# Gathered token rows laid on every second (or fourth) partition, with column picks in the copies that turn them

## The chip, the cores and the metric

One NeuronCore of a Trainium2 chip runs the whole program. The metric is the device time of one launch in microseconds (us); the number given for the kernel before is the median of three runs.

## The reference, cut to what matters

The program computes two transformer blocks on 512 tokens of width 1024, all in float32. The part that matters here is the mixture of experts of the first block: 32 experts, each token goes to its best 4.

```python
def _moe(h, w_router, b_router, w_up, b_up, w_down, b_down):
    logits = (xf @ w_router) + b_router
    top_val, top_idx = lax.top_k(logits, TOP_K)          # 4 of 32 experts
    gates = jax.nn.softmax(top_val, axis=-1)
    ...
    xs = xf[row_tok]                                     # the token rows of each expert
    ...
    def expert_block(args):
        xb, e = args
        hu = xb @ w_up[e] + b_up[e]                      # 1024 -> 2048
        x_glu = jnp.minimum(hu[:, :D_FF], SWIGLU_LIMIT)
        x_lin = jnp.clip(hu[:, D_FF:], -SWIGLU_LIMIT, SWIGLU_LIMIT)
        act = x_glu * jax.nn.sigmoid(SWIGLU_ALPHA * x_glu) * (x_lin + 1.0)
        return act @ w_down[e] + b_down[e]               # 1024 -> 1024
    ...
    out = jax.ops.segment_sum(ys * row_gate, row_tok)
```

The weights of one expert are 8 MB for the first product and 4 MB for the second.

## The kernel before, in words

The experts are sorted by how many tokens they got. `UNITS` (L32) fixes how many units of 32 rows each rank of that order gets: 6, 5, three times 4, nine times 3, thirteen times 2, four times 1, and none for the last. `RANKS` (L37) fixes the order in which the 31 ranks with units are worked on; each is one *pass* `i`. From pass 14 on, passes of 2 and of 3 units mostly alternate. Two units make a *quad* of up to 64 rows (`quads`, L1640). A quad that is not full has entries in its index list that point past the last token; they are skipped.

**Weights.** SyncE's queue (`moe_sp`, L1700) loads for each pass four pieces of 2 MB of the up weights and two of the down weights into a ring of six slots. Every piece covers all 128 partitions with 16 KB each. A load waits until TensorE has freed its slot (`load`, L163 to L167).

**Token rows.** GpSimd (`moe_gather`, L1743) gathers the rows of pass `i + 4` with one indirect DMA per quad, 4 KB a row, while pass `i` is worked on; four buffers `xg` hold them. The first quad goes to partitions 0 to 63 of a buffer, the second to 64 to 127, a third to a buffer of its own, `xg_rest`. The same queue scatters the results of a pass to memory (L1790), after a wait for VectorE's `y_ready`.

**Turning.** The products need the rows turned, so that the 1024 features lie along the partitions. TensorE does it (`turn_x`, L1821) with 128-column transposes of `tile[0:n]` into PSUM banks 6 and 7, and ScalarE copies the bank to `xgT` (`x_out`, L1970; the copy is recorded at L1975). `x_runs` (L1644) says how many rows `n` a transpose takes and how many of the eight feature blocks share one bank (`ks`): 64 rows and 8 blocks, so one piece per pass, for 1 and 2 units; 96 or 128 rows and 4 blocks, so two pieces, for 3 and 4 units; above that, 128 rows and the rest.

**The order on TensorE** (L1912 to L1924) is written out by hand: `up(i)` (L1834, matmuls at L1853, bias at L1857), `turn_x(i + 1)`, `down(i - 1)` (L1872, matmuls at L1891 and L1899, bias at L1894 and L1905), `turn_act(i)` (L1863, transposes at L1869). `up(i)` waits for the copies of its rows, `down` and `up` for the landing of their weights. After a transpose piece `m` TensorE may go on to piece `m + 1` as soon as piece `m - 1` has been copied.

**The order on ScalarE** (L1979 to L1990): the sigmoids of pass `i`, the copies of the turned rows of pass `i + 1`, the copies of the turned activations of pass `i`.

Later in the program the second block loads other weights. Two of these loads are used below for comparison: `rnn_w_out` (L2838), whose destination is partitions 0 to 95 for one DMA and 96 to 127 for the next, and the MLP weights, which cover all 128 partitions.

Of the kernel before, what the change touches and what calls it, by code (L numbers as in the profile page):

```python
# [14 lines left out]
P = 128  # L15
# [13 lines left out]
UNIT = 32  # L29


UNITS = (6, 5) + (4,) * 3 + (3,) * 9 + (2,) * 13 + (1,) * 4 + (0,)  # L32
# [4 lines left out]
RANKS = (14, 15, 0, 27, 28, 16, 1, 29, 17, 2, 30, 3, 18, 4, 19, 5, 20, 6, 21, 7, 22, 8, 23, 9, 24, 10, 25, 11, 12, 26, 13)  # L37
# [72 lines left out]
def build(nc, A, out, dbg=None):  # L110
# [3 lines left out]
    def S(name):  # L114
        if name not in sems:
            sems[name] = ctx.enter_context(nc.semaphore(name))
        return sems[name]

    with ctx:
# [28 lines left out]
        ps = ctx.enter_context(nc.psum_tensor("ps", [P, 8, CH], F32))  # L148
# [1460 lines left out]
        xg = [work[:, c:c + D] for c in (11264, 5120, 7168, 0)]  # L1609
        xg_rest = work[0:64, 6144:7168]  # L1610
        xgT = [flatT[:, j * 1536:(j + 1) * 1536].rearrange("p (k n) -> p k n", k=KT) for j in range(2)]
# [28 lines left out]
        def quads(i):  # L1640

            return [(q, min(UNITS[RANKS[i]] - 2 * q, 2), QBASE[RANKS[i]] + q) for q in range(QUADS[RANKS[i]])]

        def x_runs(i):  # L1644

            n = max(UNITS[RANKS[i]], 2) * UNIT
            if n <= 64:
                return [(xg[i % 4], 0, n, 8)]
            if n <= P:
                return [(xg[i % 4], 0, n, 4)]  # L1650
            return [(xg[i % 4], 0, P, 4), (xg_rest, P, n - P, 8)]

        x_pieces = [sum(KT // ks for _, _, _, ks in x_runs(i)) for i in range(NPASS)]
        x_piece, act_piece, up_piece = [0], [], []
        pieces, ups = x_pieces[0], 0
# [80 lines left out]
        def settle(g):  # L1738

            g.tensor_tensor(tick[:, 1:2], tick[:, 0:1], tick[:, 0:1], ALU.add)  # L1740
            g.drain()

        def moe_gather(g, i):  # L1743
            if i >= 4:
                g.wait_ge(S("xg_free"), i - 3)
            settle(g)
            for q, units, at in quads(i):
                n = units * UNIT
                to = xg[i % 4][q * 64:q * 64 + n] if q < 2 else xg_rest[0:n]
                g.indirect_dma_start(to, None, h2_dram, bass.IndirectOffsetOnAxis(ap=xsl[0:n, at:at + 1], axis=0),  # L1750
                                     bounds_check=T - 1, oob_is_err=False).then_inc(S(f"xg_in{i % 4}"), 16)

# [13 lines left out]
        def moe_pool(g):  # L1766
# [3 lines left out]
            g.wait_ge(S("h2_out"), 16 * TT)  # L1770
            g.wait_ge(S("block_y"), 64)
            moe_gather(g, 0)
            g.wait_ge(S("route_step"), ROUTE["biases"])
            moe_gather(g, 1)
            g.wait_ge(S("route_step"), ROUTE["listed"])
            moe_gather(g, 2)
            g.wait_ge(S("route_step"), ROUTE["blocks"])
            moe_gather(g, 3)
# [39 lines left out]
        def moe_pe(pe):  # L1818
            came = [0] * 4

            def turn_x(i):  # L1821
                came[i % 4] += 16 * len(quads(i))
                pe.wait_ge(S(f"xg_in{i % 4}"), came[i % 4])
                m = x_piece[i]
                for tile, r0, n, ks in x_runs(i):
                    for j in range(KT // ks):
                        if m >= 2:
                            pe.wait_ge(S("moe_turned_out"), m - 1)
                        for k in range(ks):
                            ins = pe.transpose(ps[:, 6 + m % 2, k * n:(k + 1) * n], tile[0:n, (ks * j + k) * P:(ks * j + k + 1) * P], ident[0:n, 0:n])  # L1830
                        ins.then_inc(S("moe_turned"), 1)
                        m += 1
# [136 lines left out]
        def moe_act(a):  # L1969
            def x_out(i):  # L1970
                m = x_piece[i]
                for tile, r0, n, ks in x_runs(i):
                    for j in range(KT // ks):
                        a.wait_ge(S("moe_turned"), m + 1)
                        a.copy(xgT[i % 2][:, ks * j:ks * (j + 1), r0:r0 + n],  # L1975
                               ps[:, 6 + m % 2, 0:ks * n].rearrange("p (k n) -> p k n", k=ks)).then_inc(S("moe_turned_out"), 1)
                        m += 1

            x_out(0)  # L1979
            for i in range(NPASS):  # L1980
                for q, two, at in quads(i):
                    e, n = up_piece[i] + q, two * 2 * UNIT
                    a.wait_ge(S("g_clipped"), e + 1)
                    a.activation(sbuf_[0:n, e % 2], gbuf[0:n, e % 2], ACT.Sigmoid, scale=ALPHA).then_inc(S("sig_ready"), 1)  # L1984
                if i + 1 < NPASS:
                    x_out(i + 1)
                for q, two, at in quads(i):
                    m, n = act_piece[i] + q, two * 2 * UNIT
                    a.wait_ge(S("moe_turned"), m + 1)
                    a.copy(actT[:, 4 * q:4 * q + 4, 0:n], ps[:, 6 + m % 2].rearrange("p (j n) -> p j n", j=4)[:, :, 0:n]).then_inc(S("moe_turned_out"), 1)  # L1990
            a.wait_ge(S("route_step"), ROUTE["blocks"])
            nb = a.value_load(tab[0:1, E + 2 * MAXO:E + 2 * MAXO + 1], min_val=1, max_val=MAXO)
            with a.Fori(0, nb) as b:
                a.wait_ge(S("moe_turned"), b * 2 + (PIECES + 1))
                a.copy(xgT[0][:, :, 0:BLK], ps[:, 6].rearrange("p (k n) -> p k n", k=KT)).then_inc(S("moe_turned_out"), 1)
                a.wait_ge(S("g_clipped"), b + (UPS + 1))
                a.activation(sbuf_[:, 0], gbuf[:, 0], ACT.Sigmoid, scale=ALPHA).then_inc(S("sig_ready"), 1)
                a.wait_ge(S("moe_turned"), b * 2 + (PIECES + 2))
                a.copy(actT[:, 0:4].rearrange("p k n -> p (k n)"), ps[:, 7]).then_inc(S("moe_turned_out"), 1)
# [1314 lines left out]
```

## Time and profile before

| | us |
|---|---|
| three runs | 2979.51, 2985.56, 2986.67 |
| median | 2985.56 |
| span of the profiled execution, first to last instruction | 2972.9 |
| busy in the span: TensorE matmul | 2791.1 |
| busy: VectorE, ScalarE, GpSimd | 1137.4, 465.5, 242.0 |

The page gives the profiled execution by its span; its own time as a run is not listed, and the median stands 12.7 us above the span. The expert passes lie between about 540 and 1570 us of the span. In the views, "DMA share" is the busy share of the 16 DMA engines (it can come out slightly over 1), "GB/s" what they moved, "PEclk" the granted share of TensorE's full clock.

### The profile page before, as it was taken

The numbers are of one execution on the slowest core, as the hardware profiler recorded it, in microseconds if no ns is written. First come the engines' busy times: TensorE is split into PE (matmuls) and PEld (weight loads), VectorE is DVE, ScalarE is ACT, GpSimd is POOL, SyncE is SP. The second block draws the span as 40 slices with busy tenths as digits, with TensorE's granted clock in tenths as the row PEclk, the third lists the DMA queues.
The fourth block names the chain that finished last, engine by engine and source line by source line (L and its number), as shares of the span: only waits on it lengthen the run. The fifth ranks groups of instructions, "written<-read, shape, count | busy, mean of one in ns | idle before, by whom it ended". The sixth has DMA issues, their size and how long they took to land.

```text
span 2972.9 us, 37665 instructions
## 1 busy us (share of the span) xinstructions
PE 2791.1 (94%) x15911; PEld 1383.8 (47%) x15911; DVE 1137.4 (38%) x1440; ACT 465.5 (16%) x916; POOL 242.0 (8%) x369
## 2 busy tenths in 40 slices
PE   7998889898899989999999999999999999999998
PEld 3446775532223322333333465477654334556773
DVE  3855553511111111121124253455436663444544
ACT  1112142000000000000001143000023662200001
POOL 1000011111111011101011500000000110000000
PEclk9998989899999999999999999999999999999999
DMA  9775234899999999999999131213132223221310
GB/s 340 283 255 227 100 115 163 332 358 403 391 393 395 410 408 409 407 407 407 410 413 363 31 111 64 77 67 113 57 73 56 60 63 113 106 85 57 113 57 28
DMA packets 172883, 648.31 MB, mean 218 GB/s; under 512 B 75965, under 2 KB 77573, under 8 KB 140305
## 3 DMA queue, kind: packets, MB, share of 16 engines
q1 hardware_dynamic: 156674, 607.76, 53.3%
q0 software_dynamic: 15984, 38.18, 4.1%
q8 instruction: 121, 1.98, 0.3%
q14 instruction: 40, 0.33, 0.0%
q10 hardware_dynamic: 64, 0.07, 0.0%
HBM read 626.49 MB, written 24.06 MB: 219 GB/s over the span
## 4 chain that ended last, share of the span: by engine, by line
PE 77%; DMA 14%; DVE 4%; issue 2%; ACT 1%; DVEq 1%; SPq 0%; ACTq 0%; POOL 0%; POOLq 0%
PE ps L1853 14%; PE ps L2534 10%; PE ps L2569 10%; DMA slots<-in_w_down_dram 8%; PE ps L1891 8%; PE ps L2872 4%; PE ps L2605 4%; PE ps L2243 3%; PE ps L3128 2%; DMA slots<-in_ada_w_dram 2%; PE ps L1899 2%; PE ps L2499 2%; PE ps L2416 2%; PE ps L2519 2%; PE ps L1245 2%
## 5 line engine op out<-in xcount | busy, mean ns | idle before, releaser
L1853 PE MATMUL ps<-slots,hT 128*32 128x512 f32 x5120 | 565.1, 599 | 11.9 <-DMA slots<-in_w_up_dram 10.8
L1853 PEld LDWEIGHTS ps<-slots,hT 128*32 128x32 f32 x5120 | 165.7, 111 | 386.5 <-issue 364.6
L2569 PE MATMUL ps<-slots,work 128*128 128x512 f32 x672 | 289.6, 592 | 2.8 <-DVE work L2647 2.8
L1891 PE MATMUL ps<-slots,work 128*32 128x512 f32 x2112 | 248.5, 614 | 45.6 <-DMA slots<-in_w_down_dram 45.2
L2006 DVE TENSOR_SCALAR stage<-ps 128x512 f32<-128x512 f32 (+1 forms) x47 | 32.3, 686 | 547.0 <-PE ps L1857 546.6
L2569 PEld LDWEIGHTS ps<-slots,work 128*128 128x128 f32 x672 | 127.5, 190 | 162.5 <-issue 157.8
L2534 PE MATMUL ps<-hT,slots 128*128 128x256 f32 x768 | 168.7, 379 | 0.0
L1891 PEld LDWEIGHTS ps<-slots,work 128*32 128x32 f32 x2112 | 70.9, 112 | 192.8 <-issue 187.0
L2872 PE MATMUL ps<-hT,slots 128*128 128x512 f32 x352 | 156.8, 601 | 0.0
L2534 PEld LDWEIGHTS ps<-hT,slots 128*128 128x128 f32 x768 | 145.9, 190 | 22.4 <-issue 2.9
L2744 DVE TENSOR_TENSOR work<-work,ps 128x1024 f32<-128x1024 f32 x60 | 71.6, 1219 | 165.1 <-PE ps L2569 164.9
L1984 ACT ACTIVATE modA<-stage 128x512 f32<-128x512 f32 (+1 forms) x47 | 29.6, 630 | 611.2 <-DVE stage L2006 611.2
L2605 PE MATMUL ps<-slots,work 128*128 128x512 f32 x256 | 114.3, 607 | 5.3 <-DVE work L2709 5.3
L2026 DVE COPY modB<-ps 128x512 f32<-128x512 f32 x33 | 22.8, 692 | 245.3 <-PE ps L1894 235.4
L2872 PEld LDWEIGHTS ps<-hT,slots 128*128 128x128 f32 x352 | 66.2, 192 | 91.0 <-issue 91.0
L2703 DVE TENSOR_TENSOR work<-work,ps 128x1024 f32<-128x1024 f32 x42 | 50.7, 1220 | 123.5 <-PE ps L2534 122.8
L529 PE MATMUL ps<-hT,slots 128*128 128x512 f32 x192 | 84.8, 604 | 1.0 <-DVE hT L320 1.0
L2534 PE MATMUL ps<-slots 128*128 128x256 f32 x384 | 84.8, 379 | 0.0
L2243 PE MATMUL ps<-slots,hT 128*128 128x512 f32 x192 | 83.4, 592 | 0.0
L2637 ACT ACTIVATE work<-ps 128x1024 f32<-128x1024 f32 x6 | 6.1, 1024 | 490.6 <-PE ps L2534 490.6
L2605 PEld LDWEIGHTS ps<-slots,work 128*128 128x128 f32 x256 | 49.5, 195 | 67.0 <-issue 61.0
L3128 PE MATMUL ps<-slots,work 128*128 128x512 f32 x168 | 76.1, 612 | 4.7 <-DMA slots<-in_rnn_w_out_dram 4.7
(611 smaller groups left out, 3506.1 us busy)
## 6 DMA issues: line engine op xcount, KB each, us to landing
slots<-in_w_up_dram SPq DMA_DIRECT2D x128, 2048.0 KB, 20.4
slots<-in_w_down_dram SPq DMA_DIRECT2D x64, 2048.0 KB, 19.1
slots<-in_mlp_w_dram SPq DMA_DIRECT2D x32, 2048.0 KB, 7.9
slots<-in_ada_w_dram SPq DMA_DIRECT2D x40, 1024.0 KB, 5.0
slots<-in_w_ada_dram SPq DMA_DIRECT2D x16, 1024.0 KB, 5.5
slots<-in_w_in_dram SPq DMA_DIRECT2D x5, 2048.0 KB, 15.8
slots<-in_rnn_w_in_dram SPq DMA_DIRECT2D x24, 384.0 KB, 4.2
slots<-in_w_ada_dram SPq DMA_DIRECT2D x4, 2048.0 KB, 18.5
```

Of the source, the lines that this page charges most:

```text
L529: ins = pe.matmul(ps[:, m], slots[:, s, k, m * P:(m + 1) * P], hT[:, k, :], start=k == 0, stop=k == KT - 1)
L1245: ins = pe.matmul(ps[:, 2 * (t % 2) + h], hT[:, k, t * P:(t + 1) * P], slots[:, 4 + h, k], start=k == 0, stop=k == KT - 1)
L1853: ins = pe.matmul(to, x[:, k, unit * UNIT:(unit + 1) * UNIT], upw[s][:, k % 2, col:col + CH], start=k == 0, stop=False)
L1891: ins = pe.matmul(to, actT[:, 4 * q + j, 64 * u + 32 * h:64 * u + 32 * h + 32], downw[sl[h]][:, j, half * CH:(half + 1) * CH], start=k == ...
L1899: ins = pe.matmul(to, actT[:, 4 * q + j, 32 * h:32 * h + 32], downw[sl[h]][:, j, half * CH:(half + 1) * CH], start=k == 0, stop=j == 3 and ...
L2243: ins = pe.matmul(ps[:, s], hT[:, k, t * P:(t + 1) * P], slots[:, s, k], start=k == 0, stop=k == KT - 1)
L2534: ins = pe.matmul(o, w[:, k, m * P:(m + 1) * P], x[:, k], start=k == 0, stop=k == HK - 1)
L2569: ins = pe.matmul(ps[:, bank + t], x[:, k, t * P:(t + 1) * P], w[:, k], start=k == 0, stop=k == HK - 1)
L2605: ins = pe.matmul(ps[:, 4 + 2 * (t % 2) + h], h1T[:, k, t * P:(t + 1) * P], slots[:, 2 + h, k], start=k == 0, stop=k == KT - 1)
L2744: ins = v.tensor_tensor(at, at, p_, ALU.add)
L2872: ins = pe.matmul(ps[:, m], slots[:, i % 3, k, m * P:(m + 1) * P], hT[:, k, :], start=k == 0, stop=k == KT - 1)
L3128: ins = pe.matmul(ps[:, 2 * (t % 2) + h], xr[:, n, t * P:(t + 1) * P], slots[:, RO_SLOT[h][n // 6], n % 6], start=n == 0, stop=n == RT - 1)
```

## The change

The rows of the first two quads no longer lie packed. With 2 or more units the first quad goes to the even partitions (0, 2, 4, ...), the second to the odd ones (1, 3, 5, ...); with a single unit the 32 rows go to every fourth partition. A third quad stays where it was. A transpose then always takes all 128 partitions, so every pass with up to 4 units is turned in two pieces of four 128x128 transposes; the columns that belong to no row hold what the buffer held. ScalarE's copies pick the columns that are wanted from PSUM with a stride of 4 or 2, or, where both quads are there, sort even and odd columns into two runs.

```diff
         def x_runs(i):
 
-            n = max(UNITS[RANKS[i]], 2) * UNIT
-            if n <= 64:
-                return [(xg[i % 4], 0, n, 8)]
+            n = UNITS[RANKS[i]] * UNIT
             if n <= P:
-                return [(xg[i % 4], 0, n, 4)]
+                return [(xg[i % 4], 0, P, 4)]
             return [(xg[i % 4], 0, P, 4), (xg_rest, P, n - P, 8)]
+
+        def spread(i, q, n):
+
+            tile = xg[i % 4]
+            if UNITS[RANKS[i]] == 1:
+                return tile[0:P:4]
+            return tile[q:q + 2 * n - 1:2]
...
             for q, units, at in quads(i):
                 n = units * UNIT
-                to = xg[i % 4][q * 64:q * 64 + n] if q < 2 else xg_rest[0:n]
+                to = spread(i, q, n) if q < 2 else xg_rest[0:n]
                 g.indirect_dma_start(to, None, h2_dram, ...
...
                         a.wait_ge(S("moe_turned"), m + 1)
-                        a.copy(xgT[i % 2][:, ks * j:ks * (j + 1), r0:r0 + n],
-                               ps[:, 6 + m % 2, 0:ks * n].rearrange("p (k n) -> p k n", k=ks)).then_inc(S("moe_turned_out"), 1)
+                        src, dst = ps[:, 6 + m % 2, 0:ks * n].rearrange("p (k n) -> p k n", k=ks), xgT[i % 2][:, ks * j:ks * (j + 1)]
+                        if r0:
+                            ins = a.copy(dst[:, :, r0:r0 + n], src)
+                        elif UNITS[RANKS[i]] == 1:
+                            ins = a.copy(dst[:, :, 0:UNIT], src[:, :, 0:P:4])
+                        elif UNITS[RANKS[i]] == 2:
+                            ins = a.copy(dst[:, :, 0:2 * UNIT], src[:, :, 0:P:2])
+                        else:
+                            ins = a.copy(dst[:, :, 0:P].rearrange("p k (q r) -> p k q r", q=2), src.rearrange("p k (r q) -> p k q r", q=2))
+                        ins.then_inc(S("moe_turned_out"), 1)
                         m += 1
```

## Rows read from the trace of the kernel before

**Rows 1.** The windows view, four stretches of the expert passes; columns as its header says.

```profile
core 0: us, PE busy (x) PEld busy (x) DVE busy (x) ACT busy (x) POOL busy (x), PEclk, DMA share, GB/s
540.00:700.00 160.00, 144.27 (x1320) 55.33 (x1322) 42.75 (x69) 12.91 (x22) 22.88 (x33) 0.96 0.96 370
...
700.00:800.00 100.00, 83.38 (x744) 26.97 (x740) 16.64 (x25) 7.82 (x15) 18.26 (x24) 0.91 1.01 406
800.00:870.00 70.00, 70.00 (x654) 22.53 (x650) 10.30 (x16) 4.28 (x8) 8.91 (x14) 0.98 0.95 379
870.00:1450.00 580.00, 536.50 (x4898) 174.56 (x4894) 90.93 (x137) 40.18 (x78) 61.80 (x99) 0.96 1.01 407
```

**Rows 2.** The waits, 540 to 1600 us: waiter <- releaser: us, times, longest.

```profile
PE ps L1891 <- DMA slots<-in_w_down_dram: 45.2, 10, 8.0
...
PE ps L1853 <- DMA slots<-in_w_up_dram: 10.8, 9, 3.2
PE ps L1899 <- DMA slots<-in_w_down_dram: 9.6, 2, 5.3
...
PE ps L1830 <- DMA work<-h_dram,xsl: 3.1, 1, 3.1
```

**Rows 3.** DMA issues by line: KB each, us from issue to landing.

```profile
slots<-in_w_up_dram SPq DMA_DIRECT2D x128, 2048.0 KB, 20.4
```

**Rows 4.** The chain of waits, 500 to 1600 us: start, us, what.

```profile
664.19 20.78 PE ps L1891 x192
685.13 13.84 DMA slots<-in_w_down_dram
...
838.35 27.65 PE ps L1853 x256
866.15 21.15 DMA slots<-in_w_up_dram
```

**Rows 5.** The timeline of GpSimd, 1176 to 1220 us: gathers L1750, scatters L1790.

```profile
1186.90 0.95 POOL L1790 DMA_INDIRECT y_dram<-modB,ysl  x1 [8.51 <-issue]
...
1195.95 0.98 POOL L1750 DMA_INDIRECT work<-h_dram,xsl  x1 [7.93 <-issue]
...
1207.92 1.03 POOL L1790 DMA_INDIRECT y_dram<-modB,ysl  x1 [0.90 <-issue]
...
1217.13 0.96 POOL L1750 DMA_INDIRECT work<-h_dram,xsl  x1 [7.98 <-issue]
1218.40 0.95 POOL L1750 DMA_INDIRECT work<-h_dram,xsl  x1 [0.30 <-issue]
```

**Rows 6.** The windows view, stretches in which no gather lands.

```profile
1176.00:1199.00 23.00, 23.00 (x222) 7.63 (x224) 2.39 (x4) 0.87 (x2) 3.45 (x6) 1.00 1.01 425
1204.00:1220.00 16.00, 16.00 (x156) 5.21 (x152) 0.69 (x1) 0.86 (x2) 3.31 (x5) 1.00 1.00 422
...
1360.00:1386.00 26.00, 26.00 (x246) 8.30 (x242) 2.06 (x3) 0.58 (x1) 2.52 (x5) 1.00 1.01 427
```

**Rows 7.** The windows view, stretches in which gathers land.

```profile
1221.40:1229.40 8.00, 2.38 (x16) 0.98 (x19) 2.62 (x4) 1.38 (x3) 0.00 (x0) 0.79 1.03 322
1264.00:1268.00 4.00, 4.00 (x40) 1.17 (x36) 3.73 (x7) 1.48 (x3) 0.00 (x0) 1.00 1.01 361
...
852.50:860.50 8.00, 8.00 (x80) 2.44 (x76) 0.00 (x0) 0.00 (x0) 0.00 (x0) 1.00 1.03 309
```

**Rows 8.** The windows view while `rnn_w_out` (first) and MLP weights (second) load.

```profile
2414.00:2416.00 2.00, 2.00 (x6) 0.85 (x5) 0.00 (x0) 0.20 (x1) 0.00 (x0) 1.00 1.07 244
...
2560.00:2562.00 2.00, 2.00 (x8) 1.21 (x7) 1.92 (x3) 0.00 (x0) 0.00 (x0) 1.00 1.04 396
```

**Rows 9.** The chain of waits: turning of 128, 96 and 64 rows, and `down` after.

```profile
832.96 1.02 PE ps L1830 x8
...
1028.12 0.81 PE ps L1830 x8
...
1065.21 0.64 PE ps L1830 x8
1065.85 7.05 PE ps L1891 x64
```

**Rows 10.** ScalarE's copies at L1975: durations min/median/max, forms.

```profile
L1975 ACT COPY hT<-ps x47: 372/562/589, 552.5 to 1514.1; 128x512 f32<-128x512 f32 x28, 128x384 f32<-128x384 f32 x18, 128x256 f32<-128x256 f32 x1
```

## The prediction

> **What bounds the kernel now.** The change touches only the expert passes, so I read the windows view over them first [rows 1]. From 870 to 1450 us the 16 DMA engines are busy all the time (share 1.01) at 407 GB/s, and from 700 to 800 us too (1.01, 406 GB/s). Between 540 and 700 us (0.96) and between 800 and 870 us (0.95) they are not, and there TensorE carries the time: it is busy for all of 800 to 870. The chain of waits says the same [rows 4]: it runs through TensorE until 685 us, then through a weight load, through TensorE again from 838 us, and through a load at 866 us. The waits view gives the margin on TensorE: 45.2 + 10.8 + 9.6 = 65.6 us in which it stood waiting for weights [rows 2]. A load of 2 MB lands 20.4 us after its issue [rows 3]; at 425 GB/s it takes 4.9 us, so about four lie in the queue, and the queue doesn't run dry where the share is 1.01. There, whatever makes the DMA engines move more in a microsecond shortens the time, one for one.
>
> Next, is their rate steady? It isn't. The timeline of GpSimd shows gathers issued at 1195.95, 1217.13 and 1218.40 us, and scatters of results at 1186.90 and 1207.92 us [rows 5]. Where no gather lands, though scatters do, the engines move 422 to 427 GB/s [rows 6]; I take 425. Some 4 to 12 us after the issue of a gather they move 309 to 361 GB/s, just as busy (share 1.01 to 1.03) [rows 7]. So a gather costs more than its bytes. After the pair of gathers of a 3-unit pass, 8.0 us x (1 - 322/425) = 1.9 us are lost, after a 2-unit pass 4.0 x (1 - 361/425) = 0.6 us, after a 4-unit pass 8.0 x (1 - 309/425) = 2.2 us.
>
> Summed over the stretches that DMA bounds [rows 1]: 580 x (1 - 407/425) = 24.6 us and 100 x (1 - 406/425) = 4.5 us, together **29.1 us at stake**. What gathers lose in the other two stretches is no time now, since TensorE sets it.
>
> **The change part by part.** *The destination of the gathers.* Number, bytes and issue of the gathers stay as they are: 47 from GpSimd, the same 4 KB rows, the same waits ahead of them, nothing queued differently behind. Only the partitions change. The trace of before has no gather with a step, so its price is bounded. Above: the whole loss goes, 29.1 us. Below: nothing goes, or it grows (a rival below). The row that says most is not a gather: `rnn_w_out`, dealt to partitions 0 to 95 and then 96 to 127, moves 244 GB/s with the DMA engines full (1.07), where the MLP weights over all 128 move 396 (1.04) [rows 8]. So a full DMA that writes only part of the partitions at a time loses rate on this chip, without any gather. That puts the loss on where the bytes are written, and speaks against putting it on the reading of scattered rows; the scatters, which read SBUF and write memory, cost nothing that [rows 6] shows. How much a step of two cures, no row says. Packed, any 16 rows in sequence lie on 16 neighbouring partitions; with the step on 32 (64 for a single unit), still a part of the 128. The spread doubles, and I take the loss as halved: **-14.5 us**. Both ends stay for the range.
>
> The Trainium skill, in "SBUF — State Buffer", section "Door 1: The DMA port swizzle", says that partitions 0 to 63 all lie on 8 of the 16 ports through which DMA reaches SBUF, and that four neighbouring partitions share a port. The trace agrees as far as that a part of the partitions is slower [rows 8]. By that page 64 rows with the step reach all 16 ports in total, which read simply would take away the whole loss (a rival below); but 16 rows in sequence go from 4 ports to 8, which would leave some of it.
>
> *The turning on TensorE.* Passes of 1 and 2 units (4 + 13) were turned with 64 rows, eight transposes in 0.64 us; passes of 3 units (9) with 96 rows in 0.81 us; now all take 128 rows, 1.02 us [rows 9]. That adds 17 x 0.38 + 9 x 0.21 = 8.4 us of TensorE time. Where weights bound, TensorE waits for them about once in two passes (ten waits, 45.2 us, 4.5 us each [rows 2]); a pass of 2 and one of 3 units add 0.38 + 0.21 = 0.6 us, which that wait hides. If weights came 4 us sooner in each pair, the cover would be gone and the 0.6 us would count. Where TensorE sets the time nothing hides it: before 685 us four passes of 1 or 2 units are turned, and between 800 and 866 us I allow two more, 6 x 0.38 = 2.3 us, with 0.2 us for a start with two copies where one was: **+2.5 us**.
>
> *ScalarE's copies.* 17 passes have two copies where they had one; the copies pick columns from PSUM with a stride. The median is 562 ns for 512 columns, the shortest 372 ns for 256 [rows 10]. Two of 256 cost about 0.74 us for 0.56. Of a strided read there is no row; even at twice the price, 1.5 us, it ends behind the 7.05 us of `down` that stand between the turning and the `up` that waits for the copies [rows 9]. The activations of the pass are copied after them on ScalarE, and TensorE comes to those transposes after `down` as well. So this part costs 0; without `down` in between (the first pass alone) it is the 0.2 us counted above.
>
> *The added step between pieces.* The second piece must wait for the piece before the first one to be copied, an activation copy that was done before `up` began. No wait is added for GpSimd or SyncE. The landing time of the gathers isn't on the path: rows are fetched four passes ahead, and TensorE waited for one only once, 3.1 us, at the start [rows 2].
>
> **The sum.** -14.5 + 2.5 = -12.0 us against the profiled execution's 2972.9 us gives a span of 2960.9. The median of the runs is 12.7 us above the span; applied to the median of 2985.56 us the same difference gives **2973.6 us**.
>
> **The rivals.** *A. The whole loss goes.* Then -29.1 + 2.5 = -26.6 us, 2959.0 us. For it: a destination over all 128 partitions runs at 396 to 427 GB/s [rows 6, 8]. Against: a gather deals out its rows a few at a time, so what counts is which partitions are written at one moment. TensorE's 65.6 us of waits would allow it.
>
> *B. The loss isn't the destination's.* If it belongs to reading 4 KB rows scattered over memory, or to the gather's own descriptors, the step changes nothing, and the turning's 2.5 us stay: 2988.1 us, which can't be told from no change. For it: nothing in these rows shows a gather to other partitions. Against: [rows 8].
>
> *C. The step makes it worse.* Every row now lands among partitions that other DMA engines are filling with weights. If the gathers' rows met those more often than packed ones do, or were dealt to fewer DMA engines, the loss would grow. Place: the microseconds of [rows 7]; price, if it doubles: 29.1 + 2.5 us, 3017.2 us; it decides once the 3-unit stretch falls below about 290 GB/s (a third more loss, 9.7 us). For it: 244 GB/s shows that much worse rates exist. Against: a wider destination was the faster one there.
>
> *D. The turning carries the time.* If TensorE had no slack in any pass, all of the 8.4 us would count, with no gain from DMA: 2994.0 us. It needs the waits of [rows 2] to be gone, and they are long.
>
> **How the numbers follow.** Less than 0.3%, some 9 us, can't be told from no change with this kernel. Chances: forecast 0.46, A 0.16, B 0.28, C 0.06, D 0.04. The forecast's own spread, a quarter to three quarters of the loss cured, runs from 2966 to 2981 us; about three quarters of its 0.46 lies past the bound. With A that makes 0.51 faster. B, the rest of the forecast and half of D make 0.40 the same; C, the other half of D and a little of B make 0.09 slower. The range reaches to A on one side, a little past it (2957), and past B on the other (2990): it leaves out C, D and the far ends of the others, under 0.2.
>
> **What would show it.** If the step cures half, the stretch after a 3-unit pass's gathers moves about 425 - 103/2 = 373 GB/s instead of 322, and 870 to 1450 us about 416 instead of 407. With A both stand near 425, with B where they were, with C lower. The turning shows right if a turn of a 2-unit pass takes 1.02 us, the copies number 64 instead of 47, and no new wait for ScalarE stands before an `up`. Waits for weights should shrink by about 12 us from 65.6; if they shrink and the time doesn't, the gain was taken by TensorE. A longer wait of TensorE for rows or for copies, or an `up` that starts late, would prove the turning's part wrong.

## The result, and the profile after

The changed kernel takes 2943.85 us (median of 4 runs, 2939.69 to 2946.58); the kernel before, with one more run, 2982.53 us (2971.80 to 2986.67). The ratio is 0.9875, 95% interval 0.985 to 0.990: 38.7 us faster. The forecast was 2973.6 us, and its range ended at 2957. The direction was right, the size was a third of what came.

First the windows view of the profiled execution after, whose span is 2939.9 us; columns are as in [rows 1]. Three stretches in which gathers land (8 us after the pair of a 3-unit pass, 4 us after the one of a 2-unit pass, 8 us after the pair of a 4-unit pass), then two longer ones of the expert passes:

```profile
core 0: us, PE busy (x) PEld busy (x) DVE busy (x) ACT busy (x) POOL busy (x), PEclk, DMA share, GB/s
1199.20:1207.20 8.00, 6.46 (x63) 2.86 (x64) 2.67 (x4) 1.59 (x3) 0.00 (x0) 1.00 1.03 416
1234.60:1238.60 4.00, 4.00 (x40) 1.79 (x40) 3.80 (x7) 1.78 (x4) 0.00 (x0) 1.00 1.01 426
845.10:853.10 8.00, 8.00 (x80) 2.87 (x75) 0.00 (x0) 0.00 (x0) 0.00 (x0) 1.00 1.01 424
...
870.00:1400.00 530.00, 503.35 (x4640) 167.60 (x4633) 86.48 (x130) 40.36 (x83) 58.30 (x92) 0.98 1.00 422
700.00:800.00 100.00, 87.42 (x775) 28.89 (x778) 16.63 (x25) 7.71 (x17) 17.94 (x24) 0.95 1.01 424
```

Against [rows 1] the stretch bound by DMA went from 407 to 422 GB/s, against [rows 7] the three gather stretches went from 322, 361 and 309 to 416, 426 and 424. The second and the third are the rate without gathers of [rows 6], 422 to 427; the first lies a little below it, of which more at the end of the experiments. The forecast had 373 for the first of these three and 416 for the long stretch.

The chain of waits after (start, us, what):

```profile
662.70 1.02 PE ps L1835 x8
663.72 20.78 PE ps L1896 x192
684.67 11.37 DMA slots<-in_w_down_dram
...
829.99 27.68 PE ps L1858 x256
857.83 18.31 DMA slots<-in_w_up_dram
...
1050.19 1.02 PE ps L1835 x8
1051.21 7.00 PE ps L1896 x64
...
1425.25 1.02 PE ps L1835 x8
```

The same `down` that stood at 664.19 us [rows 4] stands at 663.72, the same `up` at 829.99 in place of 838.35, the turning that was at 1065.21 us [rows 9] at 1050.19. In the chain before, the turn of pass 28 begins at 1455.30 us:

```profile
663.54 0.64 PE ps L1830 x8
...
1455.30 0.81 PE ps L1830 x8
```

From the turn at 663 us to that of pass 28 it was 791.8 us and is 762.6: 29.2 of the 33.0 us between the two spans were won there. 0.8 us came before it, 3.0 us after.

What TensorE waited for in the passes, after (waiter <- releaser: us, times, longest):

```profile
PE ps L1896 <- DMA slots<-in_w_down_dram: 21.9, 6, 5.9
...
PE ps L1858 <- DMA slots<-in_w_up_dram: 9.8, 7, 3.1
...
PE ps L1904 <- DMA slots<-in_w_down_dram: 5.8, 2, 3.4
...
PE ps L1896 <- ACT hT L1988: 2.3, 2, 1.5
```

The waits for weights were 65.6 us [rows 2] and are 37.5, so 28.1 us less. Waits of `down` for ScalarE's copies are new, but small: 2.3 us.

### The profile page after: what moved, and what is told of

Its sections match the earlier page's. It is cut to its first block, busy times and chain, and to the rows that moved or that the text cites. A ratio compares the mean times of both kernels' runs of the same rounds, so it can differ in the third digit from the quotient of the medians.

```text
span 2939.9 us, 37683 instructions
## 1 busy us (share of the span) xinstructions
PE 2778.8 (95%) x15911; PEld 1384.7 (47%) x15911; DVE 1137.0 (39%) x1440; ACT 467.3 (16%) x933; POOL 242.1 (8%) x369
## 4 chain that ended last, share of the span: by engine, by line
PE 79%; DMA 11%; DVE 4%; issue 2%; ACT 2%; DVEq 1%; SPq 0%; ACTq 0%; POOL 0%; POOLq 0%
PE ps L1858 15%; PE ps L2547 10%; PE ps L2582 10%; PE ps L1896 8%; DMA slots<-in_w_down_dram 5%; PE ps L2885 4%; PE ps L2618 4%; PE ps L2256 3%; PE ps L3141 2%; DMA slots<-in_ada_w_dram 2%; PE ps L2512 2%; PE ps L2429 2%; PE ps L2532 2%; PE ps L1245 2%; PE ps L1904 2%
```

## The experiments

A gather that costs more than its bytes (a lossy one, below) shows in the GB/s, so every run is read by the time and by the stretch after a gather. The 2-unit stretch is always that of the same pass, 4.0 us that begin about 4 us after its gather.

**The turning alone.** The rows are gathered as before, and turned as in the changed kernel.

```diff
         def spread(i, q, n):
             tile = xg[i % 4]
-            if UNITS[RANKS[i]] == 1:
-                return tile[0:P:4]
-            return tile[q:q + 2 * n - 1:2]
+            if QUADS[RANKS[i]] == 1:
+                return tile[0:0 + n]
+            return tile[q * 64:q * 64 + n]
...
-                        elif UNITS[RANKS[i]] == 1:
-                            ins = a.copy(dst[:, :, 0:UNIT], src[:, :, 0:P:4])
-                        elif UNITS[RANKS[i]] == 2:
-                            ins = a.copy(dst[:, :, 0:2 * UNIT], src[:, :, 0:P:2])
+                        elif QUADS[RANKS[i]] == 1:
+                            u = UNITS[RANKS[i]] * UNIT
+                            ins = a.copy(dst[:, :, 0:u], src[:, :, 0:0 + u])
                         else:
-                            ins = a.copy(dst[:, :, 0:P].rearrange("p k (q r) -> p k q r", q=2), src.rearrange("p k (r q) -> p k q r", q=2))
+                            ins = a.copy(dst[:, :, 0:P], src)
```

> The rows are gathered packed as before (quads on partitions 0 to 63 and 64 to 127), but every pass of up to four units is turned with 128 rows in two pieces as in the changed kernel; only the copies differ, they pick neighbouring columns. Theory (the gain is the destination of the gathers, the turning costs up to 2.5 us): the time of the kernel before plus 0 to 3 us, and 305 to 340 GB/s again in the 8 us after the gathers of a 3-unit pass. Rival (the gain comes from the other turning, for instance from freer banks or from TensorE's work spread otherwise): 20 us or more faster than before, with the gather stretches still slow.

Measured: 2978.61 us (10 runs) beside 2978.28 us for the kernel before (19 runs), ratio 1.0002, interval 0.9987 to 1.0016. Its windows view, the stretch after a 3-unit pass's gathers, after a 2-unit pass's, and the whole:

```profile
1221.80:1229.80 8.00, 4.33 (x28) 1.76 (x28) 2.67 (x4) 1.59 (x3) 0.00 (x0) 0.73 1.03 337
1263.10:1267.10 4.00, 4.00 (x39) 1.24 (x41) 3.73 (x7) 1.59 (x4) 0.00 (x0) 1.00 1.01 348
870.00:1450.00 580.00, 540.75 (x4910) 178.82 (x4906) 91.35 (x137) 42.06 (x86) 61.80 (x99) 0.96 1.01 407
```

The rates are those of the kernel before, 407 GB/s over the whole as in [rows 1]. So the other turning costs or wins nothing that these runs can tell (the interval ends at -3.9 and +4.8 us), and the gain is the destination's. The rival falls.

**Packed on partitions 32 to 95.** The same, but the passes of 1 and 2 units gather onto neighbouring partitions from 32 on; no step anywhere.

```diff
             if QUADS[RANKS[i]] == 1:
-                return tile[0:0 + n]
+                return tile[32:32 + n]
...
-                            ins = a.copy(dst[:, :, 0:u], src[:, :, 0:0 + u])
+                            ins = a.copy(dst[:, :, 0:u], src[:, :, 32:32 + u])
```

> As the run with the turning alone, but passes of 1 and 2 units gather onto the neighbouring partitions 32 to 95 (or 32 to 63) in place of 0 to 63. Theory 1 (what counts is how the whole transfer is spread over the 128 partitions, and the upper and lower half each take half of it): the 2-unit gathers lose next to nothing, 410 GB/s or more while they land; about 12 to 15 us faster than the run with the turning alone. Theory 2 (what counts is that rows in sequence don't lie next to each other, so the step itself): the same 330 to 365 GB/s as before while they land and the same time as the turning alone, within 3 us.

Measured: 2969.72 us (10 runs), ratio 0.9976, interval 0.9959 to 0.9993: 8.9 us below the turning alone on the same chip. That is less than the 12 to 15 expected, in which I had given the 2-unit passes half of the loss; thirteen 2-unit gathers at the 0.6 us that the prediction read for one come to 7.8. Its stretches after a 3-unit pass (still packed on 0 to 63 and 64 to 95) and after a 2-unit pass:

```profile
1214.30:1222.30 8.00, 3.50 (x24) 1.42 (x26) 2.57 (x4) 1.59 (x3) 0.00 (x0) 0.78 1.02 340
1255.40:1259.40 4.00, 4.00 (x40) 1.79 (x40) 3.80 (x7) 1.78 (x4) 0.00 (x0) 1.00 1.00 422
```

The 2-unit gather is free at 422 GB/s, although its rows lie next to each other; the 3-unit gathers lose as ever. It is not this one pass alone: in the 4 us that begin 4 us after each of the thirteen 2-unit gathers, the windows view has 307 to 371 GB/s with the turning alone and 410 to 428 here, but for one in which the DMA engines were not full (share 0.84). So the step is not needed for the cure. The queues' view from 1254 to 1264 us, where the gather above lands, adds something (packets, MB, share):

```profile
q0 software_dynamic: 80, 0.13, 3.5%
```

0.13 MB are 32 rows of 4 KB. They are the first half of the list, so they went to partitions 32 to 63: only to the lower half, and still cost nothing. The same run holds the counterpart. Its 1-unit passes gather onto the same partitions 32 to 63, but with a list of 32 entries, and these gathers lose: 358 to 396 GB/s in the four of them, where the changed kernel, which puts them on every fourth partition, has 403 to 430. The second of the four, here and in the changed kernel:

```profile
603.80:607.80 4.00, 4.00 (x40) 1.42 (x36) 0.00 (x0) 0.00 (x0) 0.00 (x0) 1.00 1.02 377
602.60:606.60 4.00, 4.00 (x40) 1.51 (x44) 0.00 (x0) 0.17 (x1) 0.18 (x1) 1.00 1.02 430
```

So the bytes that land on each half do not explain the loss; the entries that are skipped count too. It also rules out that starting at partition 32 is what cures.

**Packed on partitions 64 to 127.** As above with 64 in place of 32.

> As the run with the turning alone, but passes of 1 and 2 units gather onto partitions 64 to 127. Theory (one half of the partitions is as bad as the other): same time as the turning alone within 5 us, 330 to 365 GB/s while a 2-unit gather lands. Rival (the lower partitions are special, for instance because something else of the gather's own lies there): the 2-unit gathers lose nothing, 410 GB/s or more, 12 to 15 us faster.

Measured: one run of 2980.1 us. After its 2-unit gather:

```profile
1269.80:1273.80 4.00, 4.00 (x39) 1.23 (x41) 3.73 (x7) 1.59 (x4) 0.00 (x0) 1.00 1.02 365
```

365 GB/s, as on 0 to 63 (361 in [rows 7]), and 301 to 365 over all thirteen: the upper half is no better. The rival falls.

**Packed on partitions 16 to 79.** As above with 16.

> As the run with the turning alone, but passes of 1 and 2 units gather onto the neighbouring partitions 16 to 79: 48 of 64 in the lower half. Theory (the loss follows how unevenly the transfer lies on the two halves, by degrees): between 0 to 63 and 32 to 95, that is 380 to 410 GB/s while a 2-unit gather lands and about 3 to 6 us faster than the turning alone. Rival (it is all or nothing: only an even spread is free, or only a transfer in one half is slow): the time and the rate of the run on 0 to 63 or those of the run on 32 to 95.

Measured: 2985.33 us (10 runs) beside 2983.81 (17 runs), ratio 1.0009, interval 0.9993 to 1.0024. After its 2-unit gather:

```profile
1272.40:1276.40 4.00, 4.00 (x40) 1.79 (x40) 3.86 (x6) 1.78 (x4) 0.00 (x0) 1.00 1.01 365
```

Over all thirteen it is 289 to 365. No part of the loss went that these runs can tell. My theory of degrees falls, the rival stands: with 48 of 64 destinations in one half it is as slow as with all 64; of the placements tried, only those whose list is spread evenly over the halves were free.

**The rest of the 3-unit passes.** In the changed kernel the second quad of a 3-unit pass, 32 rows, goes to partitions 1, 3, ... 63. This run puts it on 1, 5, ... 125.

```diff
+            if q == 1 and n == UNIT:
+                return tile[1:P:4]
             return tile[q:q + 2 * n - 1:2]
...
+                        elif UNITS[RANKS[i]] == 3:
+                            a.copy(dst[:, :, 0:2 * UNIT], src[:, :, 0:P:2])
+                            a.drain()
+                            ins = a.copy(dst[:, :, 2 * UNIT:3 * UNIT], src[:, :, 1:P:4])
                         else:
```

> The changed kernel, but the 32 rows of the second quad of a 3-unit pass go to every fourth partition (1, 5, 9, ... 125) and not to the odd ones of the lower half (1, 3, ... 63); ScalarE copies them in a second instruction. Theory (a destination in one half is what costs): the rest of the loss after the gathers of 3-unit passes, 404 to 414 GB/s in the first of them, goes to 420 GB/s or more, and the time falls by 2 to 4 us, which is little more than the runs scatter. Rival (the loss that is left there belongs to two gathers following each other): no change in these stretches, time as the changed kernel or up to 2 us longer for the added copies.

The stretch after the first of these gathers, in the changed kernel:

```profile
944.60:952.60 8.00, 8.00 (x80) 2.97 (x76) 2.67 (x4) 1.59 (x3) 0.00 (x0) 1.00 1.00 384
```

and in this run, with a later 3-unit pass under it:

```profile
938.50:946.50 8.00, 8.00 (x80) 2.96 (x76) 2.67 (x4) 1.59 (x3) 0.00 (x0) 1.00 1.02 430
1190.80:1198.80 8.00, 4.78 (x28) 1.89 (x32) 2.67 (x4) 1.69 (x5) 0.00 (x0) 0.70 1.01 426
```

The rate rose from 384 to 430 GB/s (the changed kernel's was lower than the 404 to 414 of the expectation), and from 416 to 426 later, so among the passes of up to 4 units the last lossy gathers were those in the lower half. The time was 2939.12 us (4 runs), ratio 0.9877, interval 0.9849 to 0.9905. To tell it from the changed kernel both were run again on one chip:

> The changed kernel once more, beside the next one. Theory (the whole loss of the gathers went, and the kernel before scatters by some 10 us of itself): 2940 to 2947 us, a ratio to the kernel before of 0.985 to 0.990. Rival (part of the 38.7 us was a slow set of runs of the kernel before): a ratio of 0.991 or more.

> The changed kernel with the second quad of 3-unit passes on every fourth partition (1, 5, ... 125), on the same chip as the changed kernel. Theory (the last lossy gathers are gone, some 3 us of the DMA engines' time): 2 to 5 us below the changed kernel. Rival (its lower time in the first look was scatter): within 1.5 us of it.

Measured: the changed kernel 2943.89 us (6 runs, 2940.76 to 2958.77), ratio 0.9887, interval 0.9862 to 0.9912; the other 2947.40 us (6 runs, 2940.21 to 2951.24), ratio 0.9883, interval 0.9863 to 0.9903. So the gain of the changed kernel stands. The 2 to 5 us expected of the finer placement did not show: its median is 3.5 us higher, and the two ratios differ by 0.0004, far inside their intervals. The stretches after its 3-unit gathers are faster, but from 870 to 1400 us as a whole it moved 422 GB/s, as the changed kernel did, and 424 beside 422 when both were run again; 530 us x (1 - 422/424) would be 2.5 us (an estimate), less than these runs can tell. Whether the 18 added copies take some of it back is open.

## Why the prediction was wrong

**What held.** Between 663 and 1455 us the DMA engines set the time for the most part, what these lose to gathers is time lost, and 29.1 us of it were at stake there: 29.2 us were won, and TensorE's waits for weights shrank by 28.1. That the two agree so closely is in part luck, for the parts of the sum came out otherwise: from the turn at 663 us to the load at 866 us 7.5 us were won, where 4.5 had been counted, and from there to 1455 us 21.7, where it was 24.6. That the loss lies with the destination and not with the reading held too; rivals B and C had it otherwise. The landing time of the gathers played no part: TensorE waited for one once, 3.1 us before [rows 2] and 2.2 after.

**The step that failed** is "The spread doubles, and I take the loss as halved: -14.5 us". The loss isn't inversely proportional to how many partitions 16 rows in sequence span. On 32 to 95 the rows span 16 as before, and the loss is gone; on 16 to 79, with three quarters in one half, all of it is there. What tells the free from the lossy in these runs is whether the destinations of the DMA as a whole, skipped entries with them, lie evenly on the two halves. With the step they do for every quad but the second of the 3-unit passes and the third of the two largest, which stayed where it was, so nearly the whole loss went. This was rival A, and the reason that I gave against it, that what counts is which partitions are written at one moment, taken as 16 rows in sequence, is what the packed runs refute.

The Trainium skill's "SBUF — State Buffer", section "Door 1: The DMA port swizzle", puts partitions 0 to 63 on 8 ports and 64 to 127 on the other 8, the port being chosen by four bits of the partition's number. By that map 32 to 95 and the even partitions put 4 rows on each of the 16 ports, 0 to 63 and 64 to 127 put 8 rows on 8 ports, and 16 to 79 puts 8 rows on 4 of its 12. 32 rows on 1, 3, ... 63 put 4 on 8 ports, on every fourth partition 2 on each of 16. All the measured rates agree, if what counts is how far the fullest port lies above an even share, skipped entries counted: at twice the share in all the lossy placements, at the share itself in all the free ones. For the step of two the simple reading of the page, by the ports reached, gave the whole gain, and I had set a reading of my own, 16 rows at a time, against it. The ports reached are not enough for 16 to 79, which reaches 12 of the 16 and was as slow as 8. That the fullest port decides is a reading that fits and not one that is shown: the views here name neither port nor DMA engine, and why skipped entries count stays open.

**The smaller terms.** "+2.5 us" for the turning is neither confirmed nor refuted: alone it gave 1.0002, and the interval, 0.9987 to 1.0016, holds 0 and 2.5 us alike. The work grew as said (1.02 us a turn in the chain after, 0.64 and 0.81 before). The copies cost what contiguous ones do. In the changed kernel 256 columns picked with a stride, and 512 sorted into two runs:

```profile
L1986 ACT COPY hT<-ps x26: 347/362/375, 552.9 to 1458.4; 128x256 f32<-128x256 f32 x26
```

```profile
L1988 ACT COPY hT<-ps x28: 562/572/589, 593.0 to 1484.8; 128x512 f32<-128x512 f32 x28
```

In the run with the turning alone the same copies read neighbouring columns (busy us, mean ns; then the idle time before):

```profile
L1987 ACT COPY hT<-ps 128x512 f32<-128x512 f32 x28 | 14.7, 577 | 0.0
L1985 ACT COPY hT<-ps 128x256 f32<-128x256 f32 x26 | 8.2, 360 | 31.7 <-PE ps L1835 31.6
```

The changed kernel's means are 576 and 359 ns. And "What gathers lose in the other two stretches is no time now" doesn't hold at their ends. In the chain before, a load that TensorE waited for begins in each of them, at 685.13 and at 866.15 us, and takes 13.84 and 21.15 us [rows 4]; after they take 11.37 and 18.31. What the queue loses ahead of such a load delays it, and the 4-unit gathers of [rows 7] land at 852 to 860 us. That these are what made the difference is read from the chain and not shown by a run of its own.

**What is left.** Rival A's sum, 26.6 us off the span, would have given 2946.3; it is 2939.9. Of the 6.4 us between, 2.5 would be the turning, if it cost nothing, and 3.8 came before 663 us and after pass 28 (0.8 + 3.0). The medians differ by some us more than the spans (38.7 and 33.0), as the profiled execution of the kernel before was one of its quick ones: its runs range over 15 us. My 12.7 us between span and median carried that scatter as if it were fixed; the changed kernel's profiled run took 2941.65 us for its span of 2939.9. So even rival A's time, 2959.0 us, lies 15 us above the measured one: 6.4 by the spans, 5.7 by the medians moving more than the spans, and 3.0 as the kernel before came out at 2982.53 and not at 2985.56. The last two are within the scatter of its runs.

## What to carry to other kernels

When a stretch is bound by DMA, compare its GB/s at full DMA share with and without each small transfer in it: the difference, summed, is what a better placement can win, and here nearly all of it came back (422 of 425 GB/s). A gather that can't fill all 128 partitions should have its list, skipped entries with it, spread evenly over both halves; 32 to 95 did it without any step. Before halving an unknown price by an argument of proportion, look for the rule that would make it all or nothing and test the argument against it; the range here reached the whole gain, but nothing beyond it.

## What the runs showed of the hardware that was not expected

- A gather with a list of 64 entries onto partitions 0 to 63, 64 to 127 or 16 to 79 brings all DMA engines together down to 348 to 365 GB/s in the 4 us of its landing in the pass shown (289 to 371 over all passes); onto 32 to 95 or the even partitions it leaves them at 422 to 426.
- 32 rows that landed on 32 to 63 alone were free when the list had 64 entries, the other half skipped (422 GB/s); a list of 32 entries onto the same partitions was not (358 to 396).
- Reading PSUM with a stride of 2 or 4 elements cost ScalarE nothing: means of 359 ns for 256 columns and 253 ns for 128, where the contiguous copies took 360 and 254.
